# x tiles transposed by a DMA within SBUF, in place of TensorE transposes evicted by VectorE

**Profiler page.** How to read it: one execution, slowest core, us unless ns; L and a number is a source line. 1 busy time by engine, 2 the same in 40 slices (tenths; PEclk the granted TensorE clock), 3 DMA queues, 4 the chain that set the end, 5 groups by cost and what they waited for, 6 DMA issues and landing times.

```text
span 632.4 us, 12227 instructions; the slowest of 8 cores (628.0 to 632.4 us)
## 1 busy us (share of the span) xinstructions
PE 533.3 (84%) x3428; PEld 262.4 (41%) x3428; DVE 369.1 (58%) x1010; ACT 338.9 (54%) x580; POOL 166.9 (26%) x284
## 2 busy tenths in 40 slices
PE   0646597998999899998999899989998999997564
PEld 0315343453445444453445344534453444543221
DVE  0514515557765767566766586577657664785532
ACT  2323326664665575675657575757665765574110
POOL 5303102223231341232232223232313321333110
PEclk9987869998999999998999899999999999998866
DMA  8999972021222122223222213212322112122221
GB/s 188 219 254 201 196 128 68 34 79 57 95 106 101 68 101 101 101 101 102 100 101 101 85 58 134 100 61 101 102 100 85 52 66 68 67 99 73 75 89 67
DMA packets 25556, 64.58 MB, mean 102 GB/s; under 512 B 3473, under 2 KB 11793, under 8 KB 25490
## 3 DMA queue, kind: packets, MB, share of 16 engines
q1 hardware_dynamic: 16130, 54.88, 25.2%
q0 software_dynamic: 9360, 8.91, 10.2%
HBM read 55.92 MB, written 16.78 MB: 115 GB/s over the span
## 4 chain that ended last, share of the span: by engine, by line
PE 62%; DVE 12%; issue 8%; DMA 7%; ACT 6%; POOL 3%; DVEq 1%; ACTq 0%; POOLq 0%
PE bk L252 26%; PE bk L409 15%; PE bk L259 8%; DMA sb_wmem_bf<-wmem 7%; DVE sb_hT L641 3%; DVE sb_tO L759 2%; PE bk L268 2%; DVE sb_vhat L685 2%; POOL sb_rs L881 2%; PE bk L342 2%; ACT L514 1%; PE bk L354 1%; ACT sb_junk L580 1%; PE bk L239 1%; DVE sb_xs L635 1%
## 5 line engine op out<-in xcount | busy, mean ns | idle before, releaser
L252 PE MATMUL bk<-sb_hT,sb_win_bf 128*128 128x512 bf16 x1088 | 257.5, 381 | 6.4 <-ACT sb_sztmp L525 3.4
L252 PEld LDWEIGHTS bk<-sb_hT,sb_win_bf 128*128 128x128 bf16 x1088 | 99.2, 98 | 110.4 <-issue 12.7
L409 PE MATMUL bk<-sb_wout_bf,sb_yT 128*128 128x512 bf16 x512 | 132.5, 406 | 10.0 <-DVE sb_tO L759 6.8
L759 DVE TENSOR_TENSOR sb_tO<-bk,sb_gpost 128x512 f32<-128x512 f32 x64 | 44.0, 687 | 71.9 <-ACT sb_junk L580 71.7
L409 PEld LDWEIGHTS bk<-sb_wout_bf,sb_yT 128*128 128x128 bf16 x512 | 50.1, 102 | 78.4 <-issue 30.0
L580 ACT ACTIVATE sb_junk<-bk 128x512 bf16<-128x512 f32 x64 | 38.2, 598 | 66.2 <-PE bk L409 66.1
L259 PE MATMUL bk<-sb_win_bf,sb_hT 128*128 128x512 bf16 x256 | 67.8, 413 | 1.2 <-DMA sb_win_bf<-win 1.2
L889 POOL TENSOR_TENSOR sb_yT<-sb_tA,sb_gu 128x512 bf16<-128x512 f32 x32 | 51.2, 1599 | 57.8 <-DVE sb_tA L704 45.3
L490 ACT ACTIVATE sb_xs<-sb_xa 128x1024 bf16<-128x1024 f32 x35 | 37.0, 1056 | 25.5 <-DMA sb_xa<-mem 14.0
L869 POOL TENSOR_SCALAR sb_rrA<-sb_ssA 128x1 f32<-128x1 f32 x36 | 6.9, 192 | 160.4 <-ACT sb_xs L490 158.9
L714 DVE TENSOR_TENSOR sb_E<-sb_E,sb_EBT 128x512 bf16<-128x512 f32 (+1 forms) x64 | 45.8, 756 | 0.2 <-ACT sb_E L558 0.2
(11 more groups left out here) (84 smaller groups left out, 650.5 us busy)
## 6 DMA issues: line engine op xcount, KB each, us to landing
sb_xd<-x SPq DMA_DIRECT2D x32, 512.0 KB, 4.3
out<-sb_xd SPq DMA_DIRECT2D x32, 512.0 KB, 2.6
sb_xa<-x SPq DMA_DIRECT2D x31, 512.0 KB, 5.5
sb_win_bf<-win POOLq DMA_DIRECT2D x4, 1024.0 KB, 55.3
sb_xa<-mem SPq DMA_DIRECT2D x4, 512.0 KB, 14.9
sb_wout_bf<-wout POOLq DMA_DIRECT2D x2, 1024.0 KB, 38.6
sb_win_bf<-win POOLq DMA_DIRECT2D x1, 1280.0 KB, 20.0
sb_wmem_bf<-wmem POOLq DMA_DIRECT2D x1, 1024.0 KB, 46.1
```

The source lines that it names most:

```text
L252: r = q.matmul(out=o[:], lhsT=win_bf[:, k, col:col + P], rhs=hT[s % 2][:, k, :], start=(k == 0), stop=(k == 7))
L409: r = q.matmul(out=bk[B_D][:], lhsT=yT[n % 3][:, k, :], rhs=wout_bf[:, k, half * 512:(half + 1) * 512], start=(k == 0), stop=(k == 7))
L759: q.tensor_tensor(out=tO[:, hs], in0=bk[B_D][:], in1=gpost[:, hs], op=ALU.mult).then_inc(v_o, 1)
```

**Timings so far.**

- time, median of 3 runs: 633.59 us (633.45 to 635.3)
- profiled execution: 633.93 us; span of its slowest core 632.4 us
- TensorE busy (share of the span): 533.3 us (84%)
- VectorE: 369.1 us (58%)
- ScalarE: 338.9 us (54%)
- GpSimd: 166.9 us (26%)
- TensorE busy from 110 to 190 us, 190 to 270 us, 270 to 350 us: 75.6, 75.4, 75.2 us of 80 each, at a granted clock of 0.98
- DMA engines' mean busy share in the same three stretches: 0.20, 0.26, 0.29

**Reference program.**

```python
h = rms_norm(x, pre_norm_g)                  # (x / rms(x)) * pre_norm_g
proj = h @ w_in                              # 1024 -> 2816
a_u, a_v, sq, sk, sv, mq, z = split(proj)
y_a = chunked_spatial_gating(gelu(a_u), gelu(a_v), ...)    # 128 x 128 causal mix in each chunk
y_b = sliding_window_attention(sq, sk, sv, sinks, rel_bias)
mk, mv = split(rms_norm(mem, mem_norm_g) @ w_mem_kv)
y_c = memory_cross_attention(mq, mk, mv)
y = concat(y_a, y_b, y_c) * silu(z)
out = x + rms_norm(y @ w_out, post_norm_g)
```

**Change tried.** From x tile 6 on (the seventh), the transposes on TensorE and their eviction on VectorE are left out. VectorE's normalisation multiplies by 1/rms and by `pre_norm_g`, broadcast over the partitions in a new tile `gpreb` (128 x 1024 f32, loaded once). The sync engine then issues one DMA that transposes `xs` (128 x 1024 bf16) into the tile's columns of `hT`. The first projection piece of a group waits for those transfers; the wait of the spatial matmul for the eviction is gone. Tiles 0 to 5 and the memory tokens go as before. The scratch space for software DMA descriptors is set to 8192 bytes.

```diff
-    nc = bass.Bass("TRN2", target_bir_lowering=False)
+    nc = bass.Bass("TRN2", target_bir_lowering=False, dynamic_dma_scratch_size=8192)
...
     def sync(q):
...
+        q.dma_start(out=gpreb[:], in_=gpreb_d).then_inc(d_gpreb, 16)
         for step in range(-2, NT + 2):
             if step + 9 < NT:
                 load_x(step + 9)
...
                 q.dma_start(out=xd[n % 2][:], in_=x_d[n * P:(n + 1) * P, :]).then_inc(d_xd[n % 2], 16)
+            n = step + 8
+            if n < NT:
+                s, t = divmod(n, 4)
+                q.wait_ge(v_xs, seq_x(n) + 1)
+                if s >= 2 and t == 0:
+                    q.wait_ge(p_pj, (s - 1) * GPS)
+                q.dma_start(out=hT[s % 2][:, :, t * P:(t + 1) * P], in_=xs[n % 2][:], transpose=True).then_inc(d_tr[n % 2], 16)
...
     def tensor(q):
...
         def project(s, j):
             if j == 0:
-                q.wait_ge(v_hT, seq_x(4 * s + 3) + 1)
+                q.wait_ge(v_hT, seq_x(min(4 * s + 3, T_DMA - 1)) + 1)
+                if s:
+                    for i in range(2):
+                        q.wait_ge(d_tr[i], tr_count(4 * s + 2 + i))
...
         def spatial(n):
             q.wait_ge(v_vhat, n + 1)
-            q.wait_ge(v_hT, seq_x(min(n + 6, NT - 1)) + 1)
             if n == 0:
+                q.wait_ge(v_hT, seq_x(4) + 1)
                 q.wait_ge(v_wsT, 1)
...
-            if step + 8 < NT:
-                q.wait_ge(v_hT, seq_x(step + 8))
-                if has_n:
-                    q.wait_ge(v_pvm, n + 1)
-                transposes(seq_x(step + 8), B_S0)
...
     def scalar(q):
         def square(ja, tile):
             if ja >= 2:
-                q.wait_ge(p_tr, ja - 1)
+                if ja - 2 >= seq_x(T_DMA):
+                    q.wait_ge(d_tr[ja % 2], tr_count(ja - 6))
+                else:
+                    q.wait_ge(p_tr, ja - 1)
...
     def vector(q):
...
+        def normalise_x(n):
+            if n == T_DMA:
+                q.wait_ge(d_gpreb, 16)
+            q.wait_ge(g_rr, seq_x(n) + 1)
+            q.scalar_tensor_tensor(out=xs[n % 2][:], in0=xa[n % 3][:], scalar=rrA[n % 2][:, 0:1], in1=gpreb[:],
+                                   op0=ALU.mult, op1=ALU.mult).then_inc(v_xs, 1)
...
             if step + 8 < NT:
-                normalise(seq_x(step + 8), xa_tile(step + 8))
+                normalise_x(step + 8)
...
-            if step + 8 < NT:
-                hT_x(step + 8, B_S0)
```

More of the change, by code:

```diff
@@ L26 @@
 G_Z = (18, 19, 20, 21, 14, 15, 16, 17)
+T_DMA = 6
 PIECES = [(512, 1152), (2176, 2688), (2688, 2816), (0, 512), (1664, 2176), (1152, 1664)]
@@ L64, in build_program @@
     gmem_d = din("gmem", [P, 8])
+    gpreb_d = din("gpreb", [P, D])
     gpost_d = din("gpost", [P, D])
@@ L91, in build_program @@
     gmem = sb("gmem", [P, 8])
+    gpreb = sb("gpreb", [P, D])
     gpost = sb("gpost", [P, D])
@@ L147, in build_program @@
     d_x3 = sem("d_x3")
+    d_tr = [sem(f"d_tr{i}") for i in range(2)]
+    d_gpreb = sem("d_gpreb")
     d_xd = [sem(f"d_xd{i}") for i in range(2)]
@@ L178, in xa_tile, with tr_count @@
         return tO if n == 3 else xa[n % 3]
+    def tr_count(n):
+        return 16 * ((n - T_DMA) // 2 + 1)
     def sync(q):
@@ L645, in hT_x @@
             s, t = divmod(n, 4)
-            if s >= 2 and t == 0:
-                q.wait_ge(p_pj, (s - 1) * GPS)
             hT_out(seq_x(n), bank, gpre, hT[s % 2], t * P)
@@ L1000, in _prep_shared @@
     d["gmem"] = f(np.asarray(mem_norm_g)[0].reshape(8, P).T)
+    d["gpreb"] = f(np.broadcast_to(np.asarray(pre_norm_g)[0][None, :], (P, D)))
     d["gpost"] = f(np.broadcast_to(np.asarray(post_norm_g)[0][None, :], (P, D)))
```

**Predicted.** It took TensorE, busy 94% from 110 to 575 us, to bound the stretch where the change acts. 633.6 - 38.8 (transposes and wait) + 14 (deadline) + 5 (hidden waits) = 613.8, stated as 613 us; range 595 to 655 us.

**Effect.** New time over old: 0.9276, so faster.

| | before | after |
|---|---|---|
| time, median (4 runs each) | 634.44 us (633.45 to 636.35) | 588.57 us (588.27 to 589.59) |
| ratio, with its 95% interval | | 0.9276 (0.9249 to 0.9304) |
| profiled execution; span of its slowest core | 633.93; 632.4 us | 588.27; 586.7 us |
| TensorE busy (share of the span) | 533.3 us (84%) | 514.9 us (88%) |
| VectorE busy | 369.1 us | 353.0 us |

The change saves 45.9 us. That is more than the 38.8 us that the prediction had as its upper limit.

A forecast was written before the change was run, and what follows sets the result against it.

The forecast's parts named there:

- the 38.8 us that the prediction had as its upper limit: TensorE, 110 to 575 us: most the change could take off, 15.2 us of transposes plus 23.6 us of waiting.
- 595 us as the low end: Whole kernel: best case of the range, in which the transposing transfer meets its deadline and all is gained.
- the main mechanism: TensorE, 110 to 575 us: bounds the stretch; loses 25 tiles' transposes and the spatial matmul's wait for VectorE's eviction.
- the deadline of the new transfer: Fourth tile of each group, before its projection: transfer 6.5 us, about 4.5 us available; 2 us waiting seven times, 14 us.
- the eviction's wait vanishes: Spatial matmul on TensorE, 110 to 575 us: its wait for VectorE's eviction of the shared bank goes, 23.6 us.
- the transposes: TensorE, 110 to 575 us: transposes of 25 tiles leave, gaining 15.2 us, 0.61 us a tile.
- the 5 us for waits that were hidden: TensorE: allowance for waits on ScalarE's evictions and VectorE's gate that appear once the removed ones go, 5 us.
- VectorE is off the path: VectorE: loses 1.21 us a tile, normalisation grows from 0.74 to 1.28 us; neither counted in the time.

**Why the prediction was wrong.**

It forecast a faster kernel at 613 us, with 595 us as the low end, reached if all of 38.8 us was gained and nothing lost; it measured 588.57 us. The direction and the main mechanism held, the size did not. The step that failed is the deadline of the new transfer, for which 14 us were charged and 1.5 us measured. With that alone put right the forecast would have been about 601 us, still inside its range; the time fell below the range because the sum put at nothing the half clock behind the waits, 8.3 us.

**The main cause.** In the kernel before, TensorE's spatial matmul waited for VectorE to empty the PSUM bank that the transposes had filled, 13 times in the loop, 26.4 us. Six first projection pieces waited for the same eviction, 3.4 us, and half clock behind five of the longer waits cost 8.3 us: 38.1 of the 48.7 us by which the main loop became shorter. VectorE got to that eviction late, because in its program order it stands behind the scaling of the output, the gate and the normalisation of `gv`, which itself waited for GpSimd (1.84 us in the step at 283 us). With an operation of the eviction's length in its old place the kernel took 598.1 us; with the same instructions and only TensorE's wait for that operation it took 642.2 us. The wait is worth 44.1 us in that pair, where it is longer than in the kernel before (39.4 us). With the wait for the operation just ahead of that place, and no added work, it took 618.5 us against 587.1.

**Right: the eviction's wait vanishes.** The prediction counted 23.6 us from 110 to 575 us. All of it went, and 2.7 us more of the same wait just before 110 us, and the 3.4 us at the first projection pieces. The normalisation took 1.28 us, as forecast.

**Wrong: the deadline, the step that failed.** The prediction charged 14 us: a transfer of 6.5 us against a budget of 4.5, seven times. The transfer lands in 3.1 us, and about 4.0 us pass from its issue to the projection (0.5 us less than the budget, mostly because the projection start that it was read from had itself been held up 0.57 us by the eviction). TensorE waited once, 1.5 us. The estimate had reasoned that the transposes would run behind a load just issued on the same queue. In the changed kernel's step the order is the other way round: the next load is issued at 351.98, after the transpose's 350.66, since the sync engine now waits for the normalised tile first, and the reload of the residual had been issued 3.5 us earlier. That this order is why it lands so soon was not tested. A plain copy of the same 256 KB in the same place also lands in 3.1 us, and the kernel with it took 587.1 us. The Trainium skill, Advanced Engine Details and Errata, section X-Bar Transpose (TRN2), states that such DMAs are as fast as regular ones; these runs agree, with 3.1 us for either. The Trainium skill, VectorE: DVE Perf Modes, section The three transpose paths, gives 1309 ns for one 128 x 128 block by DMA; eight in turn would be an estimate of 10.5 us, and the measured 3.1 us for eight blocks in one DMA shows that the figure doesn't scale so.

**Missing: the clock.** The sum had no term for what follows a long wait. At the end of five of the seven waits of 2.7 to 3.0 us the granted clock fell to 0.50 (1.2 GHz) for 3.41 us, and a projection piece took 3.54 us in place of 1.89. That is 8.3 us of the gain. It could be read before the change: the clock averaged 0.98 in stretches where TensorE was 94% busy, and the timeline shows which pieces were slow.

**Too high: the transposes.** The busy time of their rows, 15.2 us for 25 tiles, was taken as path: 0.61 us a tile. The steps without any wait became shorter by 0.45 us only, 11.7 us for 26 tiles. A matmul's row starts before the row ahead of it ends; in the step of the kernel before at 281 us, the transposes start at 281.33 and the output projection ahead of them ends at 281.50, and 0.61 less 0.17 is 0.44. With the transposes alone put back the kernel took 596.9 us, 9.7 more.

**Too high: the 5 us for waits that were hidden.** The prediction expected ScalarE's evictions and VectorE's gate to hold TensorE up once the removed waits were gone. The new waits came to 0.9 us, five for the output bank. The profile before shows six waits for ScalarE's `sztmp`, 3.4 us, but they ended 0.25 us after VectorE's eviction of the tile that the waiting piece reads, and in the changed kernel that piece starts while the same ScalarE operation still runs. They were the eviction's, and went with it.

**Half right: VectorE is off the path.** Before the change it mattered only through the eviction. After it, TensorE is busy for 79.6 to 79.8 of 80 us, and 1.22 us more on VectorE in each of 26 steps cost 11.0 us, mostly through the attention outputs and the output bank. VectorE then has its old load and the longer normalisation on top. So the longer normalisation was probably affordable only because the eviction left at the same time.

The sum of what was measured: 26.4 + 3.4 (eviction) + 8.3 (half clock, 5 x 1.65) + 11.7 (transposes) - 1.5 (deadline) - 0.9 (new waits) = 47.4 us, for 48.7 us in the loop. On the slowest core of the one execution traced of each kernel the start is 2.2 us later and the tail 0.8 us longer, which leaves the 45.7 us between the two spans. What the runs don't settle is how the gain divides between the parts: put back one by one, they sum to more than together (65 us for 52.6).

**What to carry to other kernels.**

Where a busy engine waits for another to empty a shared PSUM bank, look at what stands ahead of that eviction in the other engine's program order: here the eviction took 1.21 us, and the wait up to 3.0 us, because it stood behind unrelated work. Whether the eviction moved ahead of that work, or a bank of its own for the transposes, would have gained as much was not run. Check what a wait is put down to: the engine named is the one that ended last, not always the one waited for. Count such a wait together with the granted clock of the stretch behind it, and count pipelined matmuls by how much a step without waits shrinks, not by their busy time. A transposition within SBUF can go to the DMA queues where they are a quarter busy and the result isn't needed for some 4 us after the issue; check the slack on the tile with the closest deadline.

**What the runs showed of the hardware that was not expected.**

- One DMA that transposes 128 x 1024 bf16 within SBUF landed 3.1 us after its issue (3.1 to 4.9 over 26), the same as a plain DMA of that tile (2.9 to 4.2), and the loads and stores beside it kept their times (a store 2.8 us in place of 2.6, a load of x 4.1 in place of 5.5). Its issue held the sync engine's queue for 1.23 us, against 0.61 us for the plain copy of the tile and 0.34 us for a store.
- Waits of 2.7 to 3.0 us on TensorE were mostly followed by 3.41 us at half clock (five of seven on the traced core, not the longest); in the kernel with the longer waits (39.4 us in 13) this came to 30.7 us, and in those with only short gaps (transposes alone, or the VectorE operation alone) the clock stayed at 1.00 from 110 to 530 us.
